# An encoder layer on eight cores: channel units in pairs by seven block products, and the own-token groups behind them

**Profile.** How to read it: one execution, slowest core, us unless ns; L and a number is a source line. 1 busy time by engine, 2 the same in 40 slices (tenths; PEclk the granted TensorE clock), 3 DMA queues, 4 the chain that set the end, 5 groups by cost and what they waited for, 6 DMA issues and landing times.

```text
span 448.0 us, 6143 instructions; the slowest of 8 cores (444.5 to 448.0 us)
## 1 busy us (share of the span) xinstructions
PE 440.3 (98%) x2354; PEld 368.0 (82%) x2354; DVE 244.4 (55%) x345; ACT 262.8 (59%) x384; POOL 215.0 (48%) x100
## 2 busy tenths in 40 slices
PE   8999999999999999999999999999999999999997
PEld 4889879888888888888888888888888888888776
DVE  2875317565437564446525426347473464588694
ACT  4964564564883552477723647746648545376881
POOL 0235660564494656444822826644462824751812
PEclk9999999999999999999999999999999999999999
DMA  7963770293663636222552434332271624739981
GB/s 201 321 205 87 214 214 4 60 229 103 175 151 118 159 140 186 61 81 95 175 125 76 133 103 141 96 95 95 99 228 49 144 91 141 236 107 283 336 300 54
DMA packets 18655, 66.22 MB, mean 148 GB/s; under 512 B 2081, under 2 KB 2625, under 8 KB 18626
## 3 DMA queue, kind: packets, MB, share of 16 engines
q1 hardware_dynamic: 18432, 65.74, 49.4%
q10 hardware_dynamic: 194, 0.09, 0.1%
HBM read 65.28 MB, written 0.54 MB: 147 GB/s over the span
## 4 chain that ended last, share of the span: by engine, by line
PE 81%; DMA 7%; DVE 5%; ACT 3%; POOL 2%; issue 1%; SPq 0%; DVEq 0%; ACTq 0%
PE F L1052 47%; PE O L1059 15%; DMA sb_w_stage<-w_units 7%; PE R L1066 5%; PE R L1173 4%; PE F L1059 2%; PE R L1122 2%; PE O L1157 2%; POOL sb_w_split L395 2%; PE R L1182 1%; ACT sb_w_split L528 1%; DVE sb_X L395 1%; DVE sb_cv L783 1%; DVE sb_w_split L395 1%; PE R L1206 1%
## 5 line engine op out<-in xcount | busy, mean ns | idle before, releaser
L395 POOL TENSOR_TENSOR sb_w_split<-sb_w_stage,sb_w_split 128x1024 fp32r<-128x1024 f32 (+1 forms) x81 | 192.6, 2393 | 215.0 <-ACT sb_w_split L528 203.9
L1052 PE MATMUL F<-sb_X,sb_w_split 128*128 128x512 f32 (+1 forms) x1008 | 226.0, 381 | 0.2
L1052 PEld LDWEIGHTS F<-sb_X,sb_w_split 128*128 128x128 f32 x1008 | 181.6, 188 | 36.0 <-issue 0.7
L528 ACT ACTIVATE sb_w_split<-sb_w_stage 128x1024 fp32r<-128x1024 f32 x85 | 88.9, 1059 | 82.1 <-PE F L1052 48.8
L783 DVE SCALAR_TENSOR_TENSOR sb_cv<-F,sb_cst,sb_cv 128x1023 f32<-128x1023 f32 (+2 forms) x60 | 76.9, 1282 | 71.1 <-ACT sb_cv L602 69.7
L1059 PE MATMUL O<-sb_w_split,sb_X 128*128 128x512 f32 x324 | 80.6, 396 | 0.0
L1059 PEld LDWEIGHTS O<-sb_w_split,sb_X 128*128 128x128 f32 x324 | 59.2, 188 | 11.8 <-issue 0.2
L880 DVE TENSOR_TENSOR R<-R,sb_ddt 128x512 f32<-128x512 f32 (+1 forms) x32 | 18.6, 627 | 39.6 <-PE R L1066 39.6
L602 ACT ACTIVATE sb_cv<-F,sb_cst 128x1024 f32<-128x1024 f32 x20 | 22.2, 1109 | 10.6 <-PE F L1052 10.6
L630 ACT ACTIVATE sb_xd<-R 128x512 fp32r<-128x512 f32 (+1 forms) x32 | 16.8, 540 | 16.4 <-DVE R L880 13.6
L888 DVE TENSOR_TENSOR sb_xd<-R,sb_xd 128x512 fp32r<-128x512 f32 (+1 forms) x32 | 20.0, 625 | 8.4 <-ACT sb_xd L630 4.5
(11 more groups left out here) (224 smaller groups left out, 440.3 us busy)
## 6 DMA issues: line engine op xcount, KB each, us to landing
sb_w_stage<-w_units SPq DMA_DIRECT2D x88, 512.0 KB, 4.1
sb_late<-w_units SPq DMA_DIRECT2D x8, 512.0 KB, 10.4
sb_early<-x SPq DMA_DIRECT2D x4, 512.0 KB, 9.1
sb_dec<-cs_d SPq DMA_DIRECT2D x4, 512.0 KB, 6.3
sb_kv<-w_units SPq DMA_DIRECT2D x4, 512.0 KB, 5.4
sb_ga<-w_units SPq DMA_DIRECT2D x4, 512.0 KB, 4.8
sb_cv<-x SPq DMA_DIRECT2D x3, 512.0 KB, 13.0
sb_dec<-x SPq DMA_DIRECT2D x2, 512.0 KB, 16.6
```

Of the source, the lines that this page charges most:

```text
L395: return eng.tensor_tensor(weights(w, 1)[:, at], raw_weights(w)[:, at], weights(w, 0)[:, at].bitcast(f32), ALU.subtract)
L528: nc.scalar.activation(weights(w, 0), raw_weights(w), ACT.Copy).then_inc(w_high, 1)
L1052: last = nc.tensor.matmul(bank, weights(w, wp)[:, k * P:(k + 1) * P], X[:, xp, k, tokens], start=(k == 0 and wp == 0 and xp == 0), stop=(k ...
```

**Old kernel.**

- time, median of 3 runs: 449.99 us (449.75 to 452.16)
- span of the profiled execution, slowest core: 448.0 us (cores 444.5 to 448.0)
- TensorE busy: 440.3 us, 98% of the span
- VectorE, ScalarE, GpSimd busy: 244.4, 262.8, 215.0 us
- granted TensorE clock: 1.000 on all cores
- moved by DMA: 66.22 MB, mean 148 GB/s
- chain that ended last: TensorE 81%, DMA 7%, VectorE 5%, ScalarE 3%, GpSimd 2%

**Task.**

```python
h = rms_norm(x, norm_gain)                       # (1, 1024, 1024), float32
proj = h @ w_in                                  # columns: q k v z_attn z_ssd xBC dt gates
q, k, v, z_a, z_s, xbc, dt_raw, gate_pre = jnp.split(proj, offsets, axis=-1)
o_a = window_attention(q, k, v, q_norm_gain, k_norm_gain, attn_sinks)
branch_a = (o_a * jax.nn.silu(z_a)) @ w_attn_proj
y_s = ssd_mixer(xbc, dt_raw, conv_w, conv_b, dt_bias, a_log, d_skip)   # conv over time, SiLU, chunked scan
branch_b = rms_norm(y_s * jax.nn.silu(z_s), ssd_norm_gain) @ w_ssd_proj
g_a, g_b = jnp.split(jax.nn.sigmoid(gate_pre + b_gate), 2, axis=-1)
x = x + (g_a * branch_a + g_b * branch_b) @ w_out
```

**Modification.**

- Channel units 2 to 19 are taken in nine pairs. A pair (256 channels) times 1,024 inputs times 1,024 tokens is cut into 2 x 2 blocks and computed by seven block products of 12 matmuls each (products 1, 5, 6, 2, 7, 3, 4) in place of eight, in the Winograd variant of Strassen's form.
- The sums of token blocks are made once ahead of the first pair (row, combo, combolo and COMBOHI, by GpSimd, VectorE and ScalarE). The sums of weight blocks are made for each pair by GpSimd (SUMS). Each of the seven weight blocks is split (E/e: high by ScalarE, low by GpSimd/VectorE).
- The products' results are combined in PSUM by accumulation and by copies and adds (C1, C5, C7 on ScalarE, D6, D5 on VectorE).
- Low parts are written over the raw weights, so staging buffers are gone; weights have eight half-unit slots W, and behind the last pair also half of X.
- zs0 and zs1 stand ahead of the pairs, all other own groups behind the last one; F has six banks, used in threes of pairs; `dec` has one buffer in place of two.

```diff
-OWN_GROUPS = ["kv", "c", "q", "zs0", "za", "ga", "zs1", "ap", "gb"]
+OWN_GROUPS = ["c", "zs0", "zs1", "kv", "q", "za", "ga", "gb", "ap"]
+CLASSIC = 2
+PAIRS = (NA - CLASSIC) // 2
+PRODUCTS = (1, 5, 6, 2, 7, 3, 4)
 STEPS = """
...
-A5a A5b TR3 own own own TR4 own CONV5 DECMUL0 SILU5
...
+h15 combolo1 DT zs1 H17 zs1 SUMS0 DTT e1.0 e5.0 zs1 row3 zs1 zs1 E6.0 E2.0 CS E4.0 COMBO3 D6.0 e3.0 E7.0 CST C1.0 C5.0 P1.0
+P5.0 P6.0 SUMS1 CSILU COMBOLO3 P2.0 COMBOHI3 E1.1 P7.0 TR1 P3.0 CB0 P4.0 P1.1 CONV2 C7.0 D5.0 e5.1 e6.1 e3.1 E4.1 E2.1 SILU2
...
+P3.8 YT2 L37 D5.8 P4.8 H37 h36 CONV18 L38 H38 L39 h39 CONV19 L40 DECMUL3 L41 YSQ2 L42 ST6 H40 SILU18 H41 kv kv DECEXP3 L43 L44
...
-        w_stage = sbuf("w_stage", [P, STAGE, 1024])
-        w_split = sbuf("w_split", [P, SPLIT, 2, 1024], f32r)
+        XT = sbuf("XT", [P, 3, 2, HK, HALF], f32r)
+        W = sbuf("W", [P, 2, 8, HALF], f32r)
...
+        combos = {1: X[:, :, 0:HK, HALF:], 2: X[:, :, HK:, HALF:], 3: X[:, :, HK:, 0:HALF], 4: far,
+                  5: XT[:, 0], 6: XT[:, 1], 7: XT[:, 2]}
...
+            def sums(j):
...
+                nc.gpsimd.tensor_tensor(s1, a21, a22, ALU.add).then_inc(sum_made, 1)
+                nc.gpsimd.tensor_tensor(a21, a11, a21, ALU.subtract).then_inc(sum_made, 1)
+                nc.gpsimd.tensor_tensor(s2, s1, a11, ALU.subtract).then_inc(sum_made, 1)
+                nc.gpsimd.tensor_tensor(s4, a12, s2, ALU.subtract).then_inc(sum_made, 1)
...
+                    if p == 1:
+                        pair_free(act, CLASSIC + 2 * j + 1)
+                        nc.scalar.activation(product_bank(j, 6), product_bank(j, 1), ACT.Copy).then_inc(p1_copied, 1)
+                    elif p == 5:
+                        nc.scalar.activation(p5[:], product_bank(j, 5), ACT.Copy).then_inc(p5_copied, 1)
+                    else:
+                        nc.scalar.activation(product_bank(j, 4), product_bank(j, 7), ACT.Copy).then_inc(u3_copied, 1)
...
+                    if p == 6:
+                        nc.vector.tensor_tensor(product_bank(j, 5), product_bank(j, 6), p5[:], ALU.add).then_inc(u2_added, 1)
+                    else:
+                        nc.vector.tensor_tensor(product_bank(j, 7), product_bank(j, 7), p5[:], ALU.add).then_inc(c22_ready, 1)
...
+                elif kind == "P":
+                    j, p = s[1:]
+                    wait_rest(pe, (j, p))
...
+                    if p in (1, 5):
+                        pair_free(pe, CLASSIC + 2 * j)
+                    elif p in (2, 6):
+                        pe.wait_ge(p1_copied, j + 1)
+                    elif p in (3, 7):
+                        pe.wait_ge(u2_added, j + 1)
+                    else:
+                        pe.wait_ge(u3_copied, j + 1)
+                    for k in range(HK):
+                        for wp, xp in ((0, 0), (0, 1), (1, 0)):
+                            last = nc.tensor.matmul(product_bank(j, p), place((j, p), wp, slice(k * P, (k + 1) * P)), combos[p][:, xp, k],
+                                                    start=(p in (1, 5) and k == 0 and wp == 0 and xp == 0), stop=(k == HK - 1 and wp == 1),
+                                                    skip_group_check=p not in (1, 5))
```

More of the change, by code:

```diff
@@ L142, in schedule @@
 def schedule():
-    units = {"own": iter([u for n in OWN_GROUPS for u in group_units(n)])}
+    units = {n: iter(group_units(n)) for n in OWN_GROUPS}
     for name, n in (("ssd0", NK), ("ssd1", NK), ("out0", NK // 2), ("out1", NK // 2)):
@@ L162 @@
 LAST_OF_A = {s[1]: s for s in SCHEDULE if s[0] == "A"}
-UNIT_STEPS = [s for s in SCHEDULE if s[0] == "U" or s in LAST_OF_A.values()]
+PE_WEIGHTS = [s for s in SCHEDULE if s[0] in ("U", "P") or s in LAST_OF_A.values()]
+DONE_AT = {s: i + 1 for i, s in enumerate(PE_WEIGHTS)}
+UNIT_STEPS = []
+for _s in PE_WEIGHTS:
+    if _s[0] != "P":
+        UNIT_STEPS.append(_s)
+    elif _s[2] == PRODUCTS[0]:
+        UNIT_STEPS += [("A", CLASSIC + 2 * _s[1] + n, "pair") for n in range(2)]
 UNIT_OF = {s: w for w, s in enumerate(UNIT_STEPS)}
@@ L165 @@
 UNITS = len(UNIT_STEPS)
[L166 to L181, removed]
@@ L184 @@
[L184 to L202, removed]
@@ L205, with pair_of, unit_ready, product_done @@
-SPLIT_AT, LOAD_AT = preparations()
-VECTOR_UNITS = {4: 0, 5: 1, 7: 4, 8: 4, 9: 7, 10: 7, 11: 7, 15: 11,
-                17: 12, 19: 14, 20: 15, 21: 16, 22: 18, 23: 19, 24: 20, 25: 21, 26: 21}
+def pair_of(n):
+    return (n - CLASSIC) // 2
+def unit_ready(n):
+    return DONE_AT[LAST_OF_A[n] if n < CLASSIC else ("P", pair_of(n), (3, 4)[n % 2])]
+def product_done(j, p):
+    return DONE_AT["P", j, p]
+def homes():
+    done = {("W", s): 0 for s in range(0, 8)}
+    for n in range(0, NK, 2):
+        done["X", n] = product_done(LAST_PAIR, 4 if n < HK else 3)
+    home, free, turn = {}, {}, [4, 0, 2]
+    for s in PE_WEIGHTS:
+        if s[0] == "P" and s[2] == PRODUCTS[0]:
+            j = s[1]
+            a, b, c = turn
+            turn = [c, a, b]
+            home["unit", UNIT_OF["A", CLASSIC + 2 * j, "pair"]] = ("W", a)
+            home["unit", UNIT_OF["A", CLASSIC + 2 * j + 1, "pair"]] = ("W", b)
+            for p, slot in ((1, a), (2, a + 1), (7, b), (4, b + 1), (5, 7), (6, c), (3, 6)):
+                home[j, p] = ("W", slot)
+                free[j, p] = done["W", slot]
+            for p in PRODUCTS:
+                done[home[j, p]] = product_done(j, p)
+        elif s[0] != "P":
+            tail = DONE_AT[s] > product_done(LAST_PAIR, PRODUCTS[-1])
+            places = [("W", n) for n in range(0, 8, 2)] + ([("X", n) for n in range(0, NK, 2)] if tail else [])
+            def since(place):
+                return max(done[place], done[place[0], place[1] + 1] if place[0] == "W" else 0)
+            place = min(places, key=since)
+            home["unit", UNIT_OF[s]] = place
+            free["unit", UNIT_OF[s]] = since(place)
+            done[place] = DONE_AT[s]
+            if place[0] == "W":
+                done["W", place[1] + 1] = DONE_AT[s]
+    for j in range(PAIRS):
+        for n, parts in ((0, (1, 2)), (1, (7, 4))):
+            free["unit", UNIT_OF["A", CLASSIC + 2 * j + n, "pair"]] = max(free[j, p] for p in parts)
+    return home, free
@@ new lines @@
+HOME, FREE = homes()
+STARTED = [("H", int(w[1:])) for w in SCALAR_START.split() if w[0] == "w"]
+HIGHS = STARTED + [s for s in SCHEDULE if s[0] in "HhEe"]
+HIGH_AT = {}
+LOW_AT = {}
+for _i, _s in enumerate(HIGHS):
+    _vector = _s[0] in "he" or (_i < len(STARTED) and f"w{_s[1]}" in VECTOR_START.split())
+    _key = ("unit", _s[1]) if _s[0] in "Hh" else _s[1:]
+    HIGH_AT[_key] = _i + 1
+    LOW_AT[_key] = (_vector, 1 + sum(v == _vector for v, _ in LOW_AT.values()))
+LOADED = [int(w[1:]) for w in LOADS_START.split() if w[0] == "w"] + [s[1] for s in SCHEDULE if s[0] == "L"]
@@ L211 @@
+LOAD_COUNT = {}
+for _i, _w in enumerate(LOADED):
+    LOAD_COUNT[_w] = sum(HOME["unit", v] == HOME["unit", _w] for v in LOADED[:_i + 1])
+assert sorted(LOADED) == list(range(UNITS))
 BANK_USE = {"DT": (0, 1), "DTT": (0,), "CS": (1,), "CST": (0,), "TR": (0, 1), "CB": (1,), "QT": (0, 1), "KT": (0,),
@@ L257, in C @@
             return cst[:, b + lo:(e if hi is None else b + hi)]
-        with nc.sbuf_tensor("sb_late", [P, 2, NK, T], f32) as late:
+        with nc.sbuf_tensor("sb_x_raw", [P, 2, NK, T], f32) as x_raw:
             pass
         X = sbuf("X", [P, 2, NK, T], f32r)
-        w_stage = sbuf("w_stage", [P, STAGE, 1024])
-        w_split = sbuf("w_split", [P, SPLIT, 2, 1024], f32r)
+        with nc.sbuf_tensor("sb_rows", [P, 3, 4, 1024], f32) as rows:
+            pass
+        with nc.sbuf_tensor("sb_xt_raw", [P, 3, 2, HK, HALF], f32) as xt_raw:
+            pass
+        XT = sbuf("XT", [P, 3, 2, HK, HALF], f32r)
+        with nc.sbuf_tensor("sb_w_raw", [P, 2, 8, HALF], f32) as w_raw:
+            pass
+        W = sbuf("W", [P, 2, 8, HALF], f32r)
         cv = sbuf("cv", [P, 2, T])
-        dec = sbuf("dec", [P, 2, HG, P])
-        with nc.sbuf_tensor("sb_first", [P, 6 * NT * NHS], f32) as first:
+        dec = sbuf("dec", [P, HG, P])
+        with nc.sbuf_tensor("sb_first", [P, 2 * PRIOR * 256], f32) as first:
             gain = first[:, 0:DM]
-            small = first[:, :].rearrange("p (n t h) -> p n t h", n=6, t=NT)
+            small = first[:, 0:6 * NT * NHS].rearrange("p (n t h) -> p n t h", n=6, t=NT)
         xd = sbuf("xd", [P, 2, PRIOR, 256], f32r)
@@ L276, in build @@
         cbm = sbuf("cbm", [P, P])
[L277 to L284, removed]
+        with nc.sbuf_tensor("sb_y_second", [P, 4, 2, P], f32r) as y_second:
+            pass
+        zs = sbuf("zs", [P, 2048])
+        p5 = sbuf("p5", [P, HALF])
+        with nc.sbuf_tensor("sb_csT", [P, P], f32) as cs_rows:
+            pass
+        y_first = sbuf("y_first", [P, 4, 2, P], f32r)
         dt_all = sbuf("dt_all", [P, NT, NHS])
@@ L300, in build @@
-        O = root.enter_context(nc.psum_tensor("O", [P, 2, 512], f32))
+        early = rows[:, 0]
```

(117 more changed lines are left out.)

424 lines of the change are left out of this document (243 added, 181 removed).

**Predicted.** TensorE was taken to bound the kernel; 450.0 - 25.4 (dropped matmuls) + 2 (operand sums) + 3 (late banks) + 3 (weight stream) = 432.6 us, predicted as 432.5 us, range 424 to 445.

**After the run.** New time over old: 1.148, so slower.

The change made the kernel slower: 516.8 us (515.42 to 517.25) against 450.0 us before, ratio 1.148, 95% interval 1.143 to 1.153. The forecast was 432.5 us, range 424 to 445.

What follows compares the result with a forecast made beforehand.

Steps and rivals of the forecast that it cites:

- Seven products for eight save 108 matmuls, 25.4 us.: Nine pairs of channel units: 84 matmuls in place of 96 per pair, dropping 108 matmuls or 25.4 us of TensorE.
- The chain of banks between the products costs 3 us over nine pairs.: In the pairs: bank copies and adds, covered only by one or two 2.8 us products, charged 3 us for late banks.
- The forecast's path to a slower kernel: Bank chain stalls each pair 2 us, late weight stream adds 10 us: 452.6 us; chance of slower 0.11.
- What is added falls on engines with room: Per pair, GpSimd gets about 13 us while TensorE needs about 24; VectorE goes to about 80% busy.
- 2 us for the operand sums ahead of the first pair: Ahead of the first pair: the operand sums were charged 2 us.
- 68 units stream in 106 us against some 125 us of TensorE work: 3 us more.: Behind the pairs: 35.7 MB of weights at 333 to 339 GB/s, close to TensorE's work, charged 3 us.
- everything else that TensorE does is kept, in another order: Whole kernel: TensorE's work other than the dropped matmuls stays, reordered, with no term in the sum.

**Why the prediction was wrong.**

**Main cause.** TensorE starved at both ends of the kernel, because the preparation of its operands (weight loads, splits into high and low parts, sums of token blocks) was packed into two short stretches. On the changed kernel TensorE idled 73.2 us, against 7.7 us before, 62.2 of them in these two stretches. The same matmuls also took 25.5 us longer, 18.0 us of it at the lower clock; the products saved 25.4 us. With loads and splits left out behind the pairs and the operand sums filled with zeros, the changed kernel fell from 516.8 to 463.7 us: the stretch behind the pairs from 166.6 to 126.0 us, and the first product came 17 us earlier at the median of the cores. That is most of the loss, not all: this kernel's span is still 39.3 us above the 448.0 us before less the saved 25.4, with an idle TensorE for 15.4 us ahead of the first product (11.3 of them in a wait for the dt chain) and 12.1 us in the pairs.

**"Seven products for eight save 108 matmuls, 25.4 us."** Right in the number of matmuls (2246 for 2354). The 756 matmuls of the pairs took 185.1 us against 203.4 us for the 864 before, 18.3 us less; of the missing 7.1 us, at most 1.6 are the low clock in the first 3.3 us of the pairs, and the rest isn't explained.

**"The chain of banks between the products costs 3 us over nine pairs."** Right in kind, and small as said: TensorE waited 1.5 us for the copies and adds; it idled 8.4 us in all in the pairs' 226.4 us. The forecast's path to a slower kernel, 2 us of such waits per pair and 10 us from the pace of the DMA, is not what happened.

**"What is added falls on engines with room", and "2 us for the operand sums ahead of the first pair".** In the pairs the room was there (VectorE 158.2 and GpSimd 100.8 us busy in 226.4, where about 80% and 13 us in each 24 were forecast). Ahead of them this step failed. The room was read from stretches in the middle of the channel phase (VectorE 31.7 to 39.5 us busy in 75) and the sums stand where there is none: VectorE was busy for 64.6 of the 72.6 us ahead of the first product. The sums and their low parts cost some 17 us. With GpSimd's share of them moved to VectorE the first product came only 5.4 us earlier, because behind it the wait for the chain of small VectorE steps on dt grew from 6.4 to 12.7 us on the same core. That chain used to run beside 11 us of other matmuls, with no wait of TensorE for it; the new order leaves too little beside it, and the prediction didn't look at it. The chain also got longer: 9.8 us in the kernel before, 15.5 us on the slowest core of the changed one, where GpSimd's first sums of weight blocks held up six of its steps (1.37 to 1.40 us each for 0.42).

**"68 units stream in 106 us against some 125 us of TensorE work: 3 us more."** This step failed too, and it is the larger one. TensorE's work was sized rightly: 126.0 us once nothing had to be prepared. The price was wrong by a factor of 13: the stretch took 166.6 us. I compared TensorE with one resource, the DMA, and its bandwidth was not the limit: it moved 206 to 215 GB/s there at a share of 0.62 to 0.67, where the kernel before reached 333 to 339 at 1.00. Splitting was not priced. One unit keeps TensorE for 1.4 us but needs 1.06 us of ScalarE and 2.4 us of GpSimd or 1.2 us of VectorE, beside convolution and attention. Of the 33.2 us that TensorE idled there, its waits for low parts were 10.7 us; the largest other one, 9.0 us, was for the rotary step of the attention, which GpSimd's low parts held up on VectorE.

**VectorE and GpSimd were added up as if independent.** They aren't: with two SBUF inputs a low part on VectorE takes 1.22 us alone and 2.1 us on the mean of the 30 behind the pairs, and took 5.5 us beside one long GpSimd operation. The Trainium skill says this under "SBUF — State Buffer", section "SBUF: two separate sides": the two engines share a port pair as an exclusive lock held for the whole instruction, and a VectorE operation with two SBUF inputs meets it only against a GpSimd operation that reads SBUF. The trace agrees with that: VectorE's times with an input in PSUM stayed (1280 ns for 1282), and beside GpSimd operations that only write they were 1.22 us again. But this was only a part of the loss: of the 165 us behind the pairs, the same core gained 10 with all low parts there on VectorE, and 26 with GpSimd filling in place of making low parts, which also frees GpSimd's own time.

**The order was taken as free.** The sum had "everything else that TensorE does is kept, in another order" at a price of zero. Moving just 19 own units of the kernel before behind its channel units, so that 24 stand there, with no pairs at all, took it from 449.0 to 477.5 us (95% interval of the ratio 1.061 to 1.074). The changed kernel has 44 behind its pairs, where five stood before (and it put 16 others ahead of the pairs).

**The clock was not in the sum.** The granted clock stood at 1.00 throughout the kernel before, so it seemed a constant. In the changed kernel it was 0.79 on the mean between 48 and 120.6 us: six matmuls took 2.93 us behind a wait of 7.1 us, where twelve had taken 2.91 us. Over the kernel it stood at 0.50 for 62 us, in which TensorE was busy for 36 and so lost 18.0 us.

What stays open: how the 40 us behind the pairs divide among late loads, ScalarE's queue, the shared access and the order of VectorE's queue. The runs remove them only in groups, and the gains of single edits are smaller than the sum. Open too are the 39.3 us that the kernel without this preparation keeps, apart from its wait for the dt chain, and 7.5 us of TensorE's longer busy time.

**What to carry to other kernels.**

Price a new order like a new instruction: for each stretch of it, divide every engine's work by what TensorE needs there, preparation of its operands included, and not only by the mean over the kernel. Work spread between long matmul groups is hidden; the same work packed at an end is the path. And where VectorE and GpSimd both read two SBUF operands, add their times in place of overlapping them, for small steps in a chain too.

**What the runs showed of the hardware.**

- A VectorE operation of 128x1024 float32 with both inputs in SBUF took 1.22 us beside an idle GpSimd or one that fills (954 ns each), and 5.52 us beside a GpSimd operation of 6.54 us; three took 14.31 us beside two of 6.43 and 5.34 us and the start of more. Operations of 128x512 took 2.8 us while GpSimd made low parts, for 0.68 us where GpSimd only fills, and operations of 128x256 took 1.37 us beside GpSimd's sums of 1.3 to 1.4 us, for 0.42 alone.
- Idle time on TensorE cost more than its length: 65.5 us more of it came with 18.0 us lost at the lower clock (1.2 GHz level, 0.79 granted on the mean of one stretch).
